# The SiLU gate of a streaming encoder: sigmoid by tanh in place of exp, addition and reciprocal

### What is the reference?

```python
def _merge(x, outs, gate, w_out, g, b):
    bsz, t = x.shape[0], x.shape[1]
    o = jnp.concatenate([a.reshape(bsz, t, -1) for a in outs], -1) * jax.nn.silu(gate)
    y = jnp.einsum('btd,de->bte', o, w_out)
    return _layer_norm(ALPHA * x + y, g, b)
```

### What does the change do?

With e = exp(-z) the gate before is z * 1/(1 + e). The gate after is 0.5 * z * (1 + tanh(z/2)): ScalarE computes the tanh in place of the exponential, one VectorE operation adds 1 and multiplies by z, and the factor 0.5 is taken in the multiplication with the head's output. The counts of the chain semaphore in the looped heads go down by two.

```diff
             def gate_exp(s, u):
                 act.wait_ge(gd, u + 1)
-                act.activation(split2(ES[:, :]), z2(s), ACT.Exp, scale=-1.0).then_inc(eg, 1)
+                act.activation(split2(ES[:, :]), z2(s), ACT.Tanh, scale=0.5).then_inc(eg, 1)
 
             def last_gate_exp(h):
-                act.activation(ES[:, half(h)], GB[:, 2 + h, 0:HALF], ACT.Exp, scale=-1.0).then_inc(egl, 1)
+                act.activation(ES[:, half(h)], GB[:, 2 + h, 0:HALF], ACT.Tanh, scale=0.5).then_inc(egl, 1)
...
             def gate(s, u, c, zf_n):
 
                 dve.wait_ge(eg, u + 1)
-                chain.link(dve.tensor_scalar(ES[:, :], ES[:, :], 1.0, None, ALU.add))
-                chain.link(dve.reciprocal(ES[:, :], ES[:, :]))
-                dve.tensor_tensor(split2(GA[:, :]), z2(s), split2(ES[:, :]), ALU.mult).then_inc(zf[s], 1)
+                dve.scalar_tensor_tensor(split2(GA[:, :]), split2(ES[:, :]), 1.0, z2(s), ALU.add, ALU.mult) \
+                    .then_inc(zf[s], 1)
                 dve.wait_ge(zf[s], zf_n)
                 dve.wait_ge(oe, 2 * u + 4)
-                dve.tensor_tensor(OY[:, c, :], OY[:, c, :], GA[:, :], ALU.mult).then_inc(gd, 1)
+                dve.scalar_tensor_tensor(OY[:, c, :], OY[:, c, :], 0.5, GA[:, :], ALU.mult, ALU.mult) \
+                    .then_inc(gd, 1)
...
                 dve.wait_ge(egl, 2 * l + h + 1)
-                chain.link(dve.tensor_scalar(ES[:, at], ES[:, at], 1.0, None, ALU.add))
-                chain.link(dve.reciprocal(ES[:, at], ES[:, at]))
-                ga = dve.tensor_tensor(GA[:, at], GB[:, 2 + h, 0:HALF], ES[:, at], ALU.mult)
+                ga = dve.scalar_tensor_tensor(GA[:, at], ES[:, at], 1.0, GB[:, 2 + h, 0:HALF], ALU.add, ALU.mult)
...
-                out = dve.tensor_tensor(OY[:, KC - 1, at], OY[:, KC - 1, at], GA[:, at], ALU.mult)
+                out = dve.scalar_tensor_tensor(OY[:, KC - 1, at], OY[:, KC - 1, at], 0.5, GA[:, at], ALU.mult,
+                                               ALU.mult)
...
-CH = {"fox": 12, "band": 8}
+CH = {"fox": 10, "band": 6}
```

### What did one profiled run look like?

The page is one execution under the profiler, slowest core; times in us unless marked ns, Lnnn a source line. Parts: engine busy times, 40 slices in busy tenths (PEclk is TensorE's granted clock), DMA queues, the critical chain, the costliest instruction groups (busy, mean ns, idle before and its releaser), DMA issues.

```text
span 2100.3 us, 38297 instructions
## 1 busy us (share of the span) xinstructions
PE 1990.6 (95%) x15800; PEld 1961.4 (93%) x15800; DVE 1205.8 (57%) x1665; ACT 725.8 (35%) x1081; POOL 161.9 (8%) x255
## 2 busy tenths in 40 slices
PE   2789999999999999999998999999999999999995
PEld 1689999999999999999997999999999999999995
DVE  8834444444455756777783444444445566677776
ACT  4623222222223223344563332222222322343444
POOL 6010000000000000000001100000000000000000
PEclk8899999999999999999999999999999999999997
DMA  5542222222222222365663322222222212225553
GB/s 230 197 144 91 103 101 83 99 93 100 100 86 76 69 98 87 108 223 181 222 216 132 113 99 94 100 101 100 85 90 90 98 68 84 96 71 202 182 211 124
DMA packets 54827, 254.74 MB, mean 121 GB/s; under 512 B 9149, under 2 KB 19005, under 8 KB 30801
## 3 DMA queue, kind: packets, MB, share of 16 engines
q1 hardware_dynamic: 29104, 200.45, 27.1%
q0 software_dynamic: 13344, 36.51, 5.2%
q10 hardware_dynamic: 12288, 16.52, 2.1%
HBM read 228.36 MB, written 27.70 MB: 122 GB/s over the span
## 4 chain that ended last, share of the span: by engine, by line
PE 87%; DVE 8%; ACT 3%; issue 1%; DMA 0%; DVEq 0%; ACTq 0%
PE GB L375 59%; PE GB L392 16%; PE AB L421 3%; PE AB L464 3%; DVE WL L896 2%; PE AB L432 1%; PE GB L558 1%; ACT OY L788 1%; PE AB L578 1%; DVE OY L1103 1%; ACT WH L629 1%; DVE LNB L1182 1%; DVE OY L1142 1%; DVE OY L1138 1%; DVE XL L1042 1%
## 5 line engine op out<-in xcount | busy, mean ns | idle before, releaser
L375 PE MATMUL GB<-XH,WH 128*128 128x272 f32 x3328 | 965.1, 290 | 2.6 <-DVE MVN L1154 2.6
L375 PE MATMUL GB<-XL,WH 128*128 128x272 f32 x3328 | 958.3, 288 | 0.0
L375 PE MATMUL GB<-XH,WL 128*128 128x272 f32 x3328 | 957.9, 288 | 0.0
L375 PEld LDWEIGHTS GB<-XH,WH 128*128 128x128 f32 x3328 | 626.4, 188 | 4.4 <-issue 3.0
L375 PEld LDWEIGHTS GB<-XH,WL 128*128 128x128 f32 x3328 | 626.4, 188 | 0.0
L375 PEld LDWEIGHTS GB<-XL,WH 128*128 128x128 f32 x3328 | 625.2, 188 | 0.0
L629 ACT CAST WH<-WR 128x2048 fp32r<-128x2048 f32 x184 | 351.2, 1909 | 757.8 <-PE GB L375 540.3
L896 DVE TENSOR_TENSOR WL<-WR,WH 128x2048 fp32r<-128x2048 f32 x184 | 422.3, 2296 | 296.6 <-ACT WH L629 293.3
L392 PE MATMUL GB<-XH,WH 128*128 128x272 f32 x1024 | 296.4, 289 | 5.9 <-DVE WL L896 5.9
L392 PE MATMUL GB<-XL,WH 128*128 128x272 f32 x1024 | 296.4, 289 | 0.0
L392 PE MATMUL GB<-XH,WL 128*128 128x272 f32 x1024 | 294.5, 288 | 0.0
(11 more groups left out here) (157 smaller groups left out, 1858.7 us busy)
## 6 DMA issues: line engine op xcount, KB each, us to landing
WR<-in_wt SPq DMA_DIRECT2D x184, 1024.0 KB, 4.8
XR<-out POOLq DMA_DIRECT2D x64, 136.0 KB, 2.8
out<-OY ACTq DMA_DIRECT2D x16, 544.0 KB, 3.0
out<-OY ACTq DMA_DIRECT2D x4, 1088.0 KB, 6.0
out<-KT POOLq DMA_DIRECT2D x16, 272.0 KB, 2.5
out<-VT POOLq DMA_DIRECT2D x16, 272.0 KB, 2.4
OY<-in_x_t SPq DMA_DIRECT2D x3, 1088.0 KB, 15.9
BI<-nc_rows POOLq DMA_DIRECT2D x8, 400.0 KB, 4.4
```

The lines of the kernel that those rows point to most:

```text
L375: mm = pe.matmul(GB[:, 2 * s + hf, 0:HALF], w[:, s, k, :], x[:, k, hf * HALF:(hf + 1) * HALF], start=(k == 0 and i == 0), stop=(k == KC - ...
```

### How fast was the old version?

| what | value |
|---|---|
| time, median of 3 (lowest to highest) | 2101.62 us (2101.26 to 2102.23) |
| profiled execution, its time / its span | 2101.93 us / 2100.3 us |
| mean granted TensorE clock | 0.982 |
| TensorE matmul busy | 1990.6 us, 95% |
| VectorE busy | 1205.8 us, 57% |
| ScalarE busy | 725.8 us, 35% |
| GpSimd busy | 161.9 us, 8% |
| chain that ended last, by engine | PE 87%, DVE 8%, ACT 3%, issue 1% |

### Faster or slower?

Change in run time: -0.27%.

The kernel after the change takes 2096.09 us, the median of 9 runs (2095.16 to 2097.37), against 2101.70 us before, measured beside it. The ratio is 0.9973, with a 95% interval of 0.9963 to 0.9984, so the 5.6 us are small but clear of noise.

The account below looks back on a forecast made before the run. TensorE, busy for 95% of the span, was taken as the bound. Of 3.2 us idle per layer about 0.5 would stay: 2.7 us per layer gained, 2101.6 - 5.4 = 2096.2 us, range 2093.8 to 2100.6 us.

Parts of the forecast that it names:

- The bound: In the heads, TensorE, busy for 95% of the span, runs without waiting for VectorE, so nearly all VectorE savings stay hidden.
- The sizes on the engines: Thirty full gates lose some 4.0 us each, four half gates about 2.2 us: 129 us of VectorE; merged operations cost like multiplications.
- The cap by ScalarE: Before the output projection, the last activation awaits TensorE's tile, a weight cast between: second tile's weights 1.2 us earlier, not 6.
- The first residual: At the step from heads to output projection, it comes some 3 us earlier and TensorE's 1.5 us wait for it goes.
- The idle time left: At that step, the next weight split still hangs on the mean's matmul and a ScalarE copy: about 0.5 us per layer.
- The ceiling: TensorE's idle time at the step from heads to output projection, 3.2 us per layer, caps the gain at 6.4 us.
- The other side: Two tanh table loads at each of 34 gates, holding up TensorE in looped heads: about 20 us more; chance of slower 0.05.

### Why was the prediction right, and where two of its terms missed?

The main cause: of VectorE's 126.7 us, only the addition and reciprocal of the last gate's two halves stood before something that TensorE waited for, at one place per layer, the step from the heads to the output projection. With the four half gates alone changed, the kernel took 2096.29 us, all of the gain, for 8.7 us less of VectorE's work; with the thirty full gates alone changed it took 2101.64 us, against 2101.94 us before, for 118.9 us less.

- The bound. The prediction took the heads to be paced by TensorE, so that the full gates would be nearly free. Right: TensorE issued 2023 matmuls from 600 to 850 us in both kernels, while VectorE's busy time fell from 154.1 to 130.6 us.
- The sizes on the engines. It put VectorE's saving at 129 us and the new operations at the price of the old multiplications. Measured were 126.7 us, and 720 and 432 ns for a full and a half gate, against 724 and 441 ns for the old multiplications.
- The cap by ScalarE. It said that the last gate's activation comes only when TensorE has finished the tile and that a weight cast lies between its two halves, so that the second output tile's weights would come 1.2 us earlier. VectorE starts to split them at 871.88 us before and 870.10 us after; less the 0.43 us that the kernel after was ahead when the step began, that is 1.35 us. It covered the 0.9 us wait for them.
- The first residual, from which TensorE sums the mean of the layer norm. It was to come some 3 us earlier and TensorE's 1.5 us wait for it to go. It came 4.0 us earlier (878.61 to 874.60 us), 3.6 us without the head start, and the wait went.
- The idle time left. The prediction left about 0.5 us per layer behind the mean's matmuls. This term was too small: 0.77 us are left, as much as the third of the three waits before (0.90, 1.53 and 0.76 us). That wait did not move with the gate. From the end of the mean's matmuls, ScalarE's copy and VectorE's centring, sum and split of the third output tile's weights take 3.77 us until TensorE restarts, in both kernels, and TensorE has 24 matmuls, 3.0 us, to cover them. With that split put ahead of the centring the wait was gone and the kernel took 2093.57 us.
- The ceiling. It was read as the idle time, 3.2 us per layer. This step was too small as well: a stall costs more than its recorded idle time. In a stream a matmul starts every 0.126 us and records 290 ns, so that it overlaps the next. At the first wait before, the starts stand at 873.05, 874.23 and 874.46 us: 1.41 us for two steps that take 0.25 us in a stream, a loss of 1.16 us where 0.90 us are recorded as idle. The second wait is the same: the mean's two matmuls fill 0.74 us of the chain after it and 0.47 us in a running stream, 0.27 us more. Two waits of the three went, 0.90 + 1.53 us idle and 0.26 + 0.27 us beside it, which makes 2.96 us; measured are 2.96 and 2.95 us. Over the whole step TensorE issued 215 matmuls in 30.55 us before and 215 in 27.59 us after, and its busy time fell too, from 27.36 to 26.82 us, by the 0.54 us that its idle time does not show. Two other kernels say the same. With the second half of the last gate back in its old form the step took 1.61 us longer in the first layer, where a wait of 1.34 us came back. With the third output tile's weights split early 1.04 us per layer were won for 0.77 us of idle time, and that kernel, with all three waits gone, ran 8.4 us faster than the kernel before, beyond the predicted ceiling of 6.4 us.
- That the total came out within 0.2 us is luck in part. The two errors pull against each other: 3.2 - 0.5 = 2.7 us per layer were forecast and 2.96 us came, because 0.27 us more of idle time stayed than thought and the two stalls that went gave back 0.53 us beyond theirs. The spans moved by 5.9 us and the medians by 5.6 us, where 5.4 us were forecast.
- The other side. It was that the tanh asks ScalarE for table loads, which would end near 2117 us. There are 21 loads before and after and none at the gate. The Trainium skill, "ScalarE: Activation LUTs", section "Table sets: the hidden batching unit", puts tanh in exp's set; the trace agrees.

The Trainium skill, "TensorE: Matmul & The Clock Gate", section "Single matmul latency", gives (398 + N) / 2.4 ns for one bf16 matmul at the full clock, which for 272 columns is an estimate of 279 ns. The float32 matmuls here record 290 ns, so the trace agrees within 4%. That they start every 0.126 us, with more than half of each beside its neighbours, is the trace's own number.

That each stall costs some 0.27 us beyond its idle time is read from the traces of these kernels; no run isolates it. In each layer's output projection another 0.3 to 0.4 us lie between the two profiled executions, and no run here explains that.

### What carries over to other kernels?

An operation on an engine that doesn't bound the kernel is worth what it delays at the few places where the bounding engine waits behind it. Here taking some 9 us of work off four half tiles made all of a 5.6 us gain, and taking off some 119 us elsewhere made nothing that could be measured. Find those places in the chain of waits, then ask for each wait whether its own chain contains what is being removed; one that hangs on a fixed chain behind the bounding engine's own work stays, and only another order takes it away. Compare the time that the bounding engine needs for the same work, from one instruction to another, and not its idle or busy time: here the step got 2.96 us shorter while the idle time fell by 2.42 us.

### What did the runs show of the hardware?

In the second layer's memory projection TensorE stands idle for some 5.8 us before a tile. In this idle time the granted clock falls to 0.50, its level of 1.2 GHz, and it stays there for the tile's first matmuls. The chain of the kernel before, and then that of the kernel after (start, length, what):

```profile
1115.65 7.30 PE GB L558 x48
...
1123.17 5.70 PE GB L558 x48
```

```profile
1111.91 8.46 PE GB L558 x48
...
1120.60 5.70 PE GB L558 x48
```

The next tile, of 48 matmuls as well, takes 5.70 us at the full clock. These matmuls start every 0.213 us at the lower level and every 0.119 us at the full one. TensorE's windows there (busy time and matmuls, granted clock, DMA share, GB/s), kernel before and kernel after:

```profile
1114.00:1116.00 2.00, 0.35 (x1) 0.50 0.07 23
1116.00:1118.00 2.00, 2.00 (x11) 0.50 0.58 102
1118.00:1120.00 2.00, 2.00 (x16) 0.83 1.08 430
```

```profile
1112.00:1114.00 2.00, 2.00 (x9) 0.50 0.41 78
1114.00:1116.00 2.00, 2.00 (x11) 0.50 1.04 430
1116.00:1120.00 4.00, 4.00 (x30) 0.81 0.79 304
```

The clock comes back about 3 us into the tile before and 5.5 us into it after, which gave back 1.16 us of the kernel's gain in this execution. Nothing points to the gate as the reason: with only the full gates changed the tile takes 8.52 us, with only the half gates 8.37 us, with the second half put back 7.65 us. But each kernel has one trace here, and the tile is shortest in that of the kernel before. That its length changes by chance from execution to execution is likely and not shown, nor is it shown that this makes a part of the spread of the times, 2095.16 to 2097.37 us.
